# Turning the value tiles with full 128x128 transpositions, and an earlier state sum, in a two-layer RWKV-7 and pooling step

## The diff under test

Each tile's 16 products of 64-column slices of `VC` with the identity, in two groups (`turn_v`), become 8 transpositions of 128x128 (`pe_transposes`, an existing helper that calls `nc.tensor.transpose`), under one PSUM job `tv` instead of `tv0` and `tv1`; the second group's place in PE's order falls away. All 128 tokens then lie on 128 partitions of PSUM, and ACT's two copies take 64 partitions each, the first from the lower half to the upper half of `UV`. The samples' values are turned in the same way. On DVE, `summed(0)` (state plus state sum SS0) moves from behind `gated(1, ...)`, `sample_scale` and four `low` steps to before them.

```diff
-            "... P2T", "tv0", "XT2", "tv1",
+            "... P2T", "tv", "XT2",
...
-            def turn_v(q):
-                j = jw(i, f"tv{q}")
-                w_free(pe, i, f"tv{q}")
-                settle(pe)
-                for c in range(2):
-                    for g in range(4):
-                        mm = nc.tensor.matmul(bank(j, c)[HD:P, g * P:(g + 1) * P],
-                                              WT["VC"][:, 4 * q + g, c * HD:(c + 1) * HD], ident, start=True, stop=True)
-                mm.then_inc(filled, 2)
...
-            turn_v(0)
+            j = jw(i, "tv")
+            pe_transposes(pe, j, [(bank(j, g // 4)[:, (g % 4) * P:(g % 4 + 1) * P], WT["VC"][:, g, :]) for g in range(KT)])
             w_square(pe, i, "XT2", ...)
-            turn_v(1)
...
-            w_kept(pe, i, "tv1")
+            w_kept(pe, i, "tv")
...
             j = js("tV")
-            wait_free(pe, j)
-            for g in range(KT):
-                mm = nc.tensor.matmul(bank(j, g // 4)[NS:2 * NS, (g % 4) * P:(g % 4 + 1) * P], V[:, g, SEQ:T], ident,
-                                      start=True, stop=True)
-            mm.then_inc(filled, 2)
+            pe_transposes(pe, j, [(bank(j, g // 4)[0:NS, (g % 4) * P:(g % 4 + 1) * P], V[:, g, SEQ:T]) for g in range(KT)])
...
+            def turned_v(c):
+                j = jw(i, "tv")
+                w_filled(eng, i, "tv")
+                act(UV[HD:P, c].rearrange("s (e n) -> s e n", e=2), both(j)[c * HD:(c + 1) * HD], ACT.Copy)\
+                    .then_inc(emptied[j % 4], 1)
...
-            turned("tv0", UV[HD:P, :, 0:512], slice(HD, P))
+            turned_v(0)
...
-            turned("tv1", UV[HD:P, :, 512:1024], slice(HD, P))
+            turned_v(1)
...
-            act_copy_out(eng, js("tV"), rows2(SM["UV"][NS:2 * NS]), both(js("tV"))[NS:2 * NS])
+            act_copy_out(eng, js("tV"), rows2(SM["UV"][NS:2 * NS]), both(js("tV"))[0:NS])
...
             dve_wo_split(eng, 2)
+            summed(0)
             for k in range(KT):
                 gated(1, k)
             sample_scale()
             for k in range(4):
                 low(1, k)
-            summed(0)
             decayed(1)
```

More of the change, by code:

```diff
@@ L55 @@
 J_WKV = J_SHO + 1
-WKV_JOBS = ("Q0", "Q1", "Q2", "Q3", "M", "tb0", "bonus", "P2", "tb1", "wpre", "apre", "P2T", "tv0", "XT2", "tv1",
+WKV_JOBS = ("Q0", "Q1", "Q2", "Q3", "M", "tb0", "bonus", "P2", "tb1", "wpre", "apre", "P2T", "tv", "XT2",
             "norm2", "P4", "XT3", "X", "norm3", "F", "FT", "F2", "T1a", "T1b", "T2", "F4", "NV", "T3", "AS0", "U0",
```

## What the kernel has to compute

```python
def wkv7_scan(S0, r, decay, k, v, a_vec, b_vec):
    def step(S, inp):
        r_t, w_t, k_t, v_t, a_t, b_t = inp
        sa = jnp.einsum('bhvk,bhk->bhv', S, a_t)
        S = S * w_t[:, :, None, :] + sa[..., None] * b_t[:, :, None, :] + v_t[..., None] * k_t[:, :, None, :]
        return S, jnp.einsum('bhvk,bhk->bhv', S, r_t)
    ...
out = (y * g) @ w_o
```

## The kernel as it stood

| what | before |
|---|---|
| median of 3 runs (lowest to highest) | 1417.59 us (1412.03 to 1418.1) |
| the profiled execution | 1419.58 us |
| its span in the trace | 1417.8 us |
| PE busy | 1374.5 us (97%) |
| DVE busy | 899.3 us (63%) |
| ACT busy | 658.9 us (46%) |
| PE share of the chain that ended last | 92% |
| the FFN's matmul line, L1111, in that chain | 55% |
| window 279.70 to 346.00 us (one tile): PE, DVE, ACT busy | 64.21, 51.31, 36.18 us |

### Its profile

The page is one execution under the profiler, slowest core; times in us unless marked ns, Lnnn a source line. Parts: engine busy times, 40 slices in busy tenths (PEclk is TensorE's granted clock), DMA queues, the critical chain, the costliest instruction groups (busy, mean ns, idle before and its releaser), DMA issues.

```text
span 1417.8 us, 33734 instructions
## 1 busy us (share of the span) xinstructions
PE 1374.5 (97%) x14984; PEld 1336.2 (94%) x14984; DVE 899.3 (63%) x1170; ACT 658.9 (46%) x893; POOL 29.3 (2%) x28
## 2 busy tenths in 40 slices
PE   6999999999999898999999999999999999999998
PEld 4899998988989897899999999999999999999997
DVE  6855267686875548576655657666677766645553
ACT  3533246464644535564444444434544454543443
POOL 0000002020110000000000000000000000000000
PEclk8999999999999978999999999999999999999999
DMA  4323200000031202576555554554555556446551
GB/s 127 108 90 110 75 1 3 3 3 3 3 52 39 69 31 89 159 227 194 181 184 188 173 168 149 160 164 152 176 182 171 168 168 194 150 157 200 158 169 63
DMA packets 178705, 172.42 MB, mean 122 GB/s; under 512 B 22656, under 2 KB 176584, under 8 KB 178562
## 3 DMA queue, kind: packets, MB, share of 16 engines
q1 hardware_dynamic: 178562, 170.28, 38.3%
HBM read 165.09 MB, written 5.18 MB: 120 GB/s over the span
## 4 chain that ended last, share of the span: by engine, by line
PE 92%; DVE 4%; ACT 2%; issue 1%; DMA 0%; ACTq 0%; SPq 0%; DVEq 0%
PE ps L1111 55%; PE ps L601 11%; PE ps L682 7%; PE ps L647 4%; PE ps L630 2%; PE ps L860 1%; PE ps L766 1%; PE ps L1136 1%; PE ps L869 1%; PE ps L695 1%; PE ps L812 1%; PE ps L1012 1%; PE ps L934 1%; DVE wkv_P1T L2015 1%; PE ps L850 1%
## 5 line engine op out<-in xcount | busy, mean ns | idle before, releaser
L1303 ACT ACTIVATE w_hi<-w_raw 128x1024 fp32r<-128x1024 f32 x272 | 273.4, 1053 | 451.6 <-PE ps L1111 412.9
L1759 DVE TENSOR_TENSOR w_lo<-w_raw,w_hi 128x1024 fp32r<-128x1024 f32 x272 | 321.1, 1222 | 61.8 <-ACT w_hi L1303 61.6
L1111 PE MATMUL ps<-hidden_hi,w_hi 128*128 128x256 f32 (+1 forms) x1024 | 297.7, 291 | 0.1
L1111 PE MATMUL ps<-xs_hi,w_hi 128*128 128x256 f32 (+1 forms) x1024 | 296.4, 289 | 0.0
L1111 PE MATMUL ps<-hidden_lo,w_hi 128*128 128x256 f32 (+1 forms) x1024 | 295.9, 289 | 0.0
L1111 PE MATMUL ps<-xs_lo,w_hi 128*128 128x256 f32 (+1 forms) x1024 | 295.6, 289 | 0.0
L1111 PE MATMUL ps<-hidden_hi,w_lo 128*128 128x256 f32 (+1 forms) x1024 | 294.5, 288 | 0.0
L1111 PE MATMUL ps<-xs_hi,w_lo 128*128 128x256 f32 (+1 forms) x1024 | 294.2, 287 | 0.0
L1111 PEld LDWEIGHTS ps<-hidden_hi,w_hi 128*128 128x128 f32 x1024 | 193.1, 189 | 2.2 <-DVE hidden_lo L2440 1.8
L1111 PEld LDWEIGHTS ps<-hidden_lo,w_hi 128*128 128x128 f32 x1024 | 193.0, 188 | 0.3
L1111 PEld LDWEIGHTS ps<-xs_hi,w_hi 128*128 128x128 f32 x1024 | 192.9, 188 | 0.2
(11 more groups left out here) (370 smaller groups left out, 1971.0 us busy)
## 6 DMA issues: line engine op xcount, KB each, us to landing
w_raw<-in_ffn_w SPq DMA_DIRECT2D x128, 1024.0 KB, 5.2
w_raw<-in_rwkv_w_rkv SPq DMA_DIRECT2D x12, 1024.0 KB, 5.5
w_raw<-in_rwkv_w_o SPq DMA_DIRECT2D x8, 1024.0 KB, 5.2
x_rows<-in_x_prompt SPq DMA_DIRECT2D x4, 512.0 KB, 5.4
smp_state_rows<-in_state_wkv SPq DMA_DIRECT2D x8, 256.0 KB, 6.2
out_wkv_sample<-smp_state_out SPq DMA_DIRECT2D x8, 256.0 KB
out_y_prompt<-y_rows SPq DMA_DIRECT2D x4, 512.0 KB
pool_w_whole<-in_pool_w SPq DMA_DIRECT2D x1, 1024.0 KB, 9.9
```

The costliest lines, as they stand in the source:

```text
L1111: mm = nc.tensor.matmul(bank(j, m)[:, 0:w], wt[:, k, m * P:(m + 1) * P], xt, start=(k == 0 and wt is wh and xt is xh), stop=(k == KT - 1 a ...
L1303: act(WHI[b][:, 4 * e:4 * e + 4], RAW[u % 2][:, 4 * e:4 * e + 4], ACT.Copy).then_inc(whi_half, 1)
L1759: tt(WLO[b][:, ks], RAW[u % 2][:, ks], WHI[b][:, ks].bitcast(F32), SUB).then_inc(wlo_half, 1)
```

## Expected

The prediction took the four tiles to be bound by PE, nearly always busy in a chain with ACT and DVE, with DVE limiting the gain; savings of 2.8 + 1.2 + 1.2 + 2.8 = 8.0 us gave 1409.6 us, range 1404 to 1414.5 us.

## Timing with the edit

The edit saved 0.88% of the run time.

The changed kernel took 1403.75 us (median of 4 runs, 1402.4 to 1404.86) against 1416.26 us before (1412.03 to 1418.1): a ratio of 0.9912, 95% interval 0.9891 to 0.9933, or 12.5 us less. The profiled execution took 1402.40 us and has a span of 1400.3 us.

A forecast was written before the change was run, and what follows sets the result against it.

The forecast's parts named there:

- The main cause: Four tiles of the recurrence: transpositions replace the old value products, so each tile loses 2.8 us of PE work.
- The first tile: Recurrence, first tile: DVE idles 2.69 us before the addition, so nearly all 2.8 us should come through.
- The fourth: Recurrence, last tile: DVE's preparation is for 32 samples only, so 2.8 us was taken again.
- the second and third tile: Recurrence: DVE also centres the previous tile's outputs; its idle time, 1.2 us, was the most each could save.
- The samples' own values: Samples' value products: about 0.9 us less PE work, but the gate then waits for DVE's splits; nothing counted.
- The moved state sum: Output projection: PE's 2.23 us wait before the third state product only moves to the weights' low part; nothing counted.
- The side that was feared: Every tile: PE waits for ACT, pauses bring the lower clock, some 4 us a tile: 1426 us; chance of slower 0.05.
- the sum: Whole kernel: savings of the four tiles, 2.8 + 1.2 + 1.2 + 2.8 = 8.0 us.

## Review

### Why the prediction missed its range

The forecast was 1409.6 us (8.0 us less), with a range from 1404; measured were 1403.75 us, 12.5 us less. The main cause was named rightly: the transpositions save TensorE work in the chain of the four tiles. One group of 8 records in 1.09 us replaces two groups of 16 records in 1.96 us each. With the transpositions alone the kernel took 1404.55 us, while with the state sum alone moved it took 1416.21 us against 1416.36 us.

- The first tile, where DVE had 2.69 us of slack, was to gain 2.8 us; it gained 2.5 us (67.05 to 64.54 us). The fourth was to gain 2.8 us; between traces at full clock it gained 2.7 us (63.77 to 61.05 us). Both sizes held.
- In the second and third tile DVE was to limit the gain to its idle time, taken as 1.2 us each. The mechanism is right: in the third tile of the changed kernel DVE has no pause left up to the addition, and PE waits for it. The size was too small: three pauses were added up and two more, of 0.17 and 0.18 us, left out. The tiles gained 2.1 and 1.6 us (67.23 to 65.15 and 66.79 to 65.15 us), 1.3 us more together than forecast. All five pauses of the third tile make 1.56 us, and those of the second are as long, so the second tile gained more than they allow; where the other 0.5 us come from stays open.
- The samples' own values were to bring nothing, and there is no gain to see: from the samples' first product to the gate, with the clock near full, it is 14.39 us in a trace of the old kernel (475.21 to 489.60) and 14.56 us in the changed one (467.96 to 482.52). The reason was another than the one given, a wait of the gate for DVE's splits. The products fell from 1.94 to 1.05 us, and PE's wait for an ACT copy before the gate grew from 2.60 to 3.16 us.
- The moved state sum was to bring nothing, because DVE's work ahead of the weights' low part stays the same. Right: the time between the two output units around it is 14.43 us before and 14.44 us after, one pause of 4.86 us in place of 2.23 and 1.15 us.
- The side that was feared, pauses in the tiles that bring the lower clock, did not come: the clock is 1.00 in all four tiles of both traces of the changed kernel. With the transpositions alone it was 0.97 in the fourth tile (0.57 from 422 to 426 us), but PE had no pause there, and the time was still 1404.55 us.

The step that failed is the sum: it let the clock in only as a danger on the slower side, and had no term for a clock that gets better. The runs showed one. The mean granted clock was 0.981 in 63 runs of the unchanged kernel and 0.984 in 10 runs of the changed one. The 0.003 are worth about 4 us, an estimate from the unchanged kernel's own runs (1419.7 us at 0.978, 1410.5 us at 0.985). At one and the same clock the change gains 6.7 to 8.9 us, which is what was forecast; the four tiles of two traces at full clock give 8.95 us, 0.95 us more than forecast. The measured medians differ by 11.4 to 12.5 us. The forecast also started high: 1417.59 us was the median of 3 runs, and that of the 63 runs is 1415.3 us. So that the transpositions gain about 8 us was foreseen, but the time fell below the range because of the clock and the starting point.

Why the clock is higher stays open. Times of the unchanged kernel lie between 1410.1 and 1420.2 us, those of the changed one between 1402.4 and 1406.8 us; the fastest of each are 7.7 us apart, the slowest 13.4 us. So the long executions at a low clock were not seen with the changed kernel. With the new form in the fourth tile alone (1.3 us gained) or in the first three alone (5.9 us) the mean clock was 0.981, as before. The samples' values, which have the new form only where all four tiles have it too, were never turned alone. The unchanged kernel measured against itself came out 0.9978 (0.9958 to 0.9997), so some of the rest may also be the draw of few runs.

### What to carry over

Where a product with the identity only turns a tile, use the transposition, and at full width: for the same 128x128 block it was one record of 273 ns where the products took four. Then read the idle times of the engine that answers, all of them down to the short ones: they show about how much the tile can give back (here 1.6 us of pauses, and gains of 2.1 and 1.6 us). Moving work about on that engine, as with the state sum, only moved the pause (4.86 us in place of 2.23 and 1.15 us). Before differences of under 1% are explained from two traces, take a second trace of the unchanged kernel, and compare the mean granted clocks of all runs: a difference in clock is part of the result, and has to be named apart from the work.

### What was not expected of the hardware

One program on one core varied by 9.1 us between two traced executions with nothing changed, and the granted clock (0.978 and 0.985) is enough to account for it. In the first of them, the lower level was held for most of 427 to 435 us in the fourth tile (0.57 in the window) while PE was busy without a break; in the second trace the same tile ran at 1.00. The lower level came at this place, behind the narrow products for the samples, in two more kernels: with the transpositions alone and with the transpositions in the fourth tile alone (0.57 from 422 to 426 us and from 427 to 431 us, PE busy throughout). The Trainium skill, "TensorE: Matmul & The Clock Gate", Part 1, says that the number of slow matmuls at the start of one kernel differs from run to run, since the monitor of activity does not start with the kernel. These traces differ from run to run too, though in the middle of the kernel.

The tiles of both traces of the changed kernel kept a granted clock of 1.00 with 8 transpositions in each. The same page of the Trainium skill, Part 4, says that the full clock does not engage in transpose mode. The traces here differ: 8 transpositions took 1.09 us at a clock of 1.00, and a row of 32 that both kernels have behind the fourth tile took 3.66 us at 1.00, the same pace. Where the clock fell to the lower level in the fourth tile with the transpositions alone, 8 of them took 1.97 us.
